# A depthwise convolution and its LayerNorm, reordered over two output buffers

**Profile.** The page is one execution under the profiler, slowest core; times in us unless marked ns, Lnnn a source line. Parts: engine busy times, 40 slices in busy tenths (PEclk is TensorE's granted clock), DMA queues, the critical chain, the costliest instruction groups (busy, mean ns, idle before and its releaser), DMA issues.

```text
span 3903.3 us, 50462 instructions; the slowest of 8 cores (3875.4 to 3903.3 us)
## 1 busy us (share of the span) xinstructions
PE 3097.3 (79%) x18346; PEld 1532.5 (39%) x18346; DVE 1159.2 (30%) x2406; ACT 1229.8 (32%) x2294; POOL 150.8 (4%) x289
## 2 busy tenths in 40 slices
PE   9497769898996956989895975898896976988930
PEld 9343335333443523533353532443353533423420
DVE  0603310244334241024435143014435041044222
ACT  0312231455331223135632123135532223155001
POOL 0000000000000000000000000000000000000000
PEclk9998779867997977986797986996797987967965
DMA  3540033211684102321086400431176403411734
GB/s 50 157 81 2 1 56 52 38 17 17 143 195 92 18 1 47 60 38 17 17 185 152 87 2 1 85 55 17 22 174 142 87 2 54 75 22 28 184 105 112
DMA packets 175698, 262.31 MB, mean 67 GB/s; under 512 B 14880, under 2 KB 104800, under 8 KB 174944
## 3 DMA queue, kind: packets, MB, share of 16 engines
q0 software_dynamic: 42832, 134.40, 21.5%
q1 hardware_dynamic: 132624, 124.70, 10.5%
HBM read 339.33 MB, written 54.10 MB: 101 GB/s over the span
## 4 chain that ended last, share of the span: by engine, by line
PE 65%; ACT 10%; DMA 10%; DVE 10%; issue 4%; SPq 1%; ACTq 0%; DVEq 0%; POOL 0%; POOLq 0%
PE ps L391 65%; ACT zt L391 7%; DVE zt L391 6%; DMA xscr<-zt 5%; DMA zt<-xscr 3%; DVE hT L391 2%; ACT L391 2%; DMA zt<-xT 1%; DVE gy L391 1%; SPq L394 1%; DMA ring<-w_in_r 1%; ACT hT L391 0%; ACT gy L391 0%; ACTq L1045 0%; DMA ring<-w_mkv_r 0%
## 5 line engine op out<-in xcount | busy, mean ns | idle before, releaser
L391 PE MATMUL ps<-hT,ring 128*128 128x384 bf16 (+3 forms) x6848 | 1437.7, 363 | 65.3 <-DMA ring<-w_in_r 38.4
L391 PE MATMUL ps<-zt 128*128 128x512 bf16 (+8 forms) x2612 | 673.9, 388 | 106.7 <-DVE zt L391 51.9
L391 PEld LDWEIGHTS ps<-hT,ring 128*128 128x128 bf16 x6848 | 481.5, 99 | 465.8 <-issue 135.3
L391 PE MATMUL ps<-gy,ring 128*128 128x384 bf16 (+3 forms) x2816 | 569.1, 354 | 2.6 <-DVE zt L391 2.4
L391 ACT ACTIVATE zt<-ps 128x512 bf16<-128x512 f32 (+11 forms) x658 | 291.1, 486 | 752.7 <-PE ps L391 655.8
L391 DVE TENSOR_TENSOR zt<-ps,zt 128x512 f32<-128x512 f32 (+9 forms) x468 | 278.8, 605 | 765.0 <-PE ps L391 604.1
L391 PEld LDWEIGHTS ps<-zt 128*128 128x128 bf16 (+5 forms) x2612 | 290.3, 140 | 447.3 <-issue 325.4
L391 PE MATMUL ps<-hsT,ring 128*128 128x16 bf16 x2432 | 426.4, 175 | 4.1 <-DVE zt L391 4.1
L391 PEld LDWEIGHTS ps<-hsT,ring 128*128 128x128 bf16 x2432 | 243.6, 100 | 320.7 <-issue 51.4
L391 ACT ACTIVATE zt<-zt 64x512 f32<-64x512 f32 (+9 forms) x506 | 311.9, 618 | 160.5 <-DMA zt<-xscr 109.2
L391 ACT ACT_TABLE_LOAD x117 | 150.1, 1283 | 637.2 <-PE ps L391 581.4
(11 more groups left out here) (93 smaller groups left out, 1277.5 us busy)
## 6 DMA issues: line engine op xcount, KB each, us to landing
ring<-w_in_r POOLq DMA_DIRECT2D x152, 512.0 KB, 5.4
ring<-w_out_r POOLq DMA_DIRECT2D x64, 512.0 KB, 6.5
xscr<-zt SPq DMA_DIRECT2D x128, 256.0 KB, 6.1
zt<-xscr SPq DMA_DIRECT2D x96, 256.0 KB, 6.2
ring<-w_mkv_r POOLq DMA_DIRECT2D x32, 512.0 KB, 8.7
zt<-xT SPq DMA_DIRECT2D x12, 1024.0 KB, 5.9
zt<-memT SPq DMA_DIRECT2D x8, 1024.0 KB, 9.1
zt<-xT SPq DMA_DIRECT2D x32, 256.0 KB, 7.5
```

The costliest lines, as they stand in the source:

```text
L391: return T.op(eng, (lambda e: getattr(e, meth)(*args, **kw)), r=tuple(r), w=tuple(w))
```

**Timings so far.**

| | before |
|---|---|
| time, median of 3 | 3899.86 us (3896.27 to 4095.46) |
| the profiled execution | 3904.87 us, span 3903.3 us |
| PE busy | 3097.3 us (79%) |
| VectorE busy | 1159.2 us (30%) |
| ScalarE busy | 1229.8 us (32%) |
| chain that ended last | PE 65%, ACT 10%, DMA 10%, DVE 10% |
| 384 matmuls of the pointwise projection | 69.3 us busy, 185.8 us idle before them, for ScalarE |
| 44 builds of `dg` | 187.5 us busy, 4288 ns each |

**Reference program.**

```python
h = rms_norm(x, norm_g)
z = h @ w_in                       # split into a_val, a_glu, a_gate, and the parts of B and C
u = a_val * jax.nn.sigmoid(a_glu)  # 512 channels
conv_in = jnp.concatenate([conv_left, u], axis=1)
c = causal_dwconv(conv_in, conv_w, conv_b)          # width 31, each channel by itself
c = jax.nn.silu(layer_norm(c, conv_ln_g, conv_ln_b))  # over the 512 channels of a frame
c = c @ w_pw + b_pw
y_a = c * jax.nn.silu(a_gate)
# group B: sliding-window attention, group C: attention to 256 memory tokens
y = jnp.concatenate([y_a, y_b, y_c], axis=-1) @ w_out
x = x + y
```

**Change tried.** The convolution of a group becomes one function and its LayerNorm another. The convolution's output gets a second buffer, and the convolution of group g+1 is recorded before the LayerNorm of group g. To make room, the square, the mean, the variance and the projection's temporary move over the buffer of the sigmoid (`sg32`), with a further barrier between the input projections and the first group. The barrier itself changes from a `nop` to a small activation.

```diff
+    barscr = sb("barscr", [1, 16], F32)
     def phase_barrier():
-        T.op("act", (lambda e: e.nop(nofuse=True)), r=(), w=ZA)
+        T.op("act", (lambda e: e.activation(out=barscr[0:1, 0:8], in_=barscr[0:1, 8:16], func=AF.Copy)), r=(), w=ZA)
...
+    I("dve", "memset", (), ZA, barscr[:], 0.0)
...
-        cvo = cz.get([128, 4, 528], F32)
+        cvos = [cz.get([128, 4, 528], F32) for _ in range(2)]
         LT = 256
         cbb = cz.get([128, 4, LT], BF16)
-        sqb = cz.get([128, 4, LT], BF16)
-        m32 = cz.get([128, LT], F32)
-        var = cz.get([128, LT], F32)
-        pw32 = cz.get([128, LT], F32)
+        cza = Carver()
+        cza.off = 4 * TW * 2
+        sqb = cza.get([128, 4, LT], BF16)
+        m32 = cza.get([128, LT], F32)
+        var = cza.get([128, LT], F32)
+        pw32 = cza.get([128, LT], F32)
...
         ck("A1_%d" % l)
+        phase_barrier()
         groups = [[t] for t in tiles_main[:-1]] + [tiles_main[-1:] + [("s", 16)]]
-        for grp in groups:
+        def conv_stage(gi):
+            grp = groups[gi]
+            cvo = cvos[gi % 2]
+            cid = ("cvo", gi % 2)
...
-                    I("act", "activation", (P(b), "par") + ZA, ("cvo",), out=cvo[:, c, gc:gc + n], in_=psb[b][:, 0:n],
+                    I("act", "activation", (P(b), "par") + ZA, (cid,), out=cvo[:, c, gc:gc + n], in_=psb[b][:, 0:n],
...
+        def ln_stage(gi):
+            grp = groups[gi]
+            cvo = cvos[gi % 2]
+            cid = ("cvo", gi % 2)
...
+        conv_stage(0)
+        for gi in range(len(groups)):
+            if gi + 1 < len(groups):
+                conv_stage(gi + 1)
+            ln_stage(gi)
```

More of the change, by code:

```diff
@@ L566, in _build_body @@
         dg_rr = [0]
-        cvo = cz.get([128, 4, 528], F32)
+        cvos = [cz.get([128, 4, 528], F32) for _ in range(2)]
         LT = 256
         cbb = cz.get([128, 4, LT], BF16)
-        sqb = cz.get([128, 4, LT], BF16)
-        m32 = cz.get([128, LT], F32)
-        var = cz.get([128, LT], F32)
-        pw32 = cz.get([128, LT], F32)
+        sg_off = cz.off
+        cza = Carver()
[4 more added lines that the diff above has]
+        pw32 = cza.get([128, LT], F32)
+        assert cza.off <= 4 * TW * 2 + (TW + 16) * 4
         for c in range(4):
@@ L608, in _build_body, with gcols_of @@
         ck("A1_%d" % l)
+        phase_barrier()
         groups = [[t] for t in tiles_main[:-1]] + [tiles_main[-1:] + [("s", 16)]]
-        for grp in groups:
+        def gcols_of(grp):
             col = 0
-            gcols = []
+            res = []
             for (t0, n) in grp:
-                gcols.append(col)
+                res.append(col)
                 col += n
+            return res
+        def conv_stage(gi):
+            grp = groups[gi]
+            cvo = cvos[gi % 2]
+            cid = ("cvo", gi % 2)
+            gcols = gcols_of(grp)
             for c in range(4):
@@ L639, in _build_body @@
                     cs = gc + s0
-                    I("dve", "tensor_copy", ("cvo",) + ZA, ("cbb",), out=cbb[:, :, 0:sn], in_=cvo[:, :, cs:cs + sn])
-                    I("act", "activation", ("cvo",) + ZA, ("sqb",), out=sqb[:, :, 0:sn], in_=cvo[:, :, cs:cs + sn], func=AF.Square)
+                    I("dve", "tensor_copy", (cid,) + ZA, ("cbb",), out=cbb[:, :, 0:sn], in_=cvo[:, :, cs:cs + sn])
+                    I("act", "activation", (cid,) + ZA, ("sqb",), out=sqb[:, :, 0:sn], in_=cvo[:, :, cs:cs + sn], func=AF.Square)
                     bm, bq_ = nbank(), nbank()
@@ L654, in _build_body @@
                     I("act", "activation", ("var",) + ZA, ("var",), out=var[:, 0:sn], in_=var[:, 0:sn], func=AF.Exp, scale=-0.5)
-                    I("dve", "tensor_tensor", ("cvo", "m32") + ZA, ("cvo",), out=cvo[:, :, cs:cs + sn], in0=cvo[:, :, cs:cs + sn],
+                    I("dve", "tensor_tensor", (cid, "m32") + ZA, (cid,), out=cvo[:, :, cs:cs + sn], in0=cvo[:, :, cs:cs + sn],
                       in1=m32[:, 0:sn].unsqueeze(1).to_broadcast([128, 4, sn]), op=ALU.subtract)
-                    I("dve", "tensor_tensor", ("cvo", "var") + ZA, ("cvo",), out=cvo[:, :, cs:cs + sn], in0=cvo[:, :, cs:cs + sn],
+                    I("dve", "tensor_tensor", (cid, "var") + ZA, (cid,), out=cvo[:, :, cs:cs + sn], in0=cvo[:, :, cs:cs + sn],
                       in1=var[:, 0:sn].unsqueeze(1).to_broadcast([128, 4, sn]), op=ALU.mult)
                     for c in range(4):
-                        I("act", "activation", ("cvo", "par") + ZA, ("cbb",), out=cbb[:, c, 0:sn], in_=cvo[:, c, cs:cs + sn],
+                        I("act", "activation", (cid, "par") + ZA, ("cbb",), out=cbb[:, c, 0:sn], in_=cvo[:, c, cs:cs + sn],
                           func=AF.Silu, bias=P_[:, 40 + c:41 + c], scale=P_[:, 36 + c:37 + c])
```

**Forecast.** The prediction took the tensor engine's filter matmuls, alternating with waits for serial LayerNorm chains, to set the convolution's time. Terms 4 × 9 + 4 + 4 − 34 gave about 10 us more: 3908 us, 8 times in 10 between 3890 and 3928.

**After the run.** New time over old: 1.0031, so close to no change.

The changed kernel takes 1.0031 times the time of the kernel before (95% interval 1.0017 to 1.0044), about 12 us more: 3907.8 to 3914.6 us, against 3895.1 to 3901.5 before (3894.8 to 3907.3 in the runs taken beside the experiments). In many executions the cores of one die run at a lower granted clock and the kernel takes some per cent longer; all numbers from here on are of executions without that, or of the cores of a die without it.

The account below looks back on a forecast made before the run.

Parts of the forecast that it names:

- the LayerNorm chains: Convolution stretch: serial ScalarE and VectorE chains all stay exposed, 8.57 us idle before one pointwise projection; the new order touches them little.
- One wait for filter tables: Before the second group's filters: one table wait and its slow restart go per layer, 8.6 us, four times about 34 us.
- The new barrier: Between gate projection and first filters: late tables start the filters 7.2 us later on a slow clock, 9 us per layer.
- The third layer: Its first group is 128 frames wide; four builds in a row outlast its matmuls, estimated 4 us more.
- Adjacent LayerNorms and barriers as activations: LayerNorms recorded next to each other and barriers that are now real activations add some 4 us.
- the two large terms: Per layer: the removed table wait, about 34 us less in all, and the new barrier, 4 × 9 us more.
- the two of 4 us: 4 us more for builds in the third layer; some 4 us more for adjacent LayerNorms and barriers as activations.

**Why the prediction was right.**

The main cause: the two halves of the change pay for each other. The new order alone takes 28 us off (3860.0 us against 3888.0, in the median span of a die's cores, averaged over dies), and the barrier that its buffers were given puts 39 us back (3898.9). The measured ratio of 1.0031 (1.0017 to 1.0044), about 12 us, is the difference. Below, the stretch is the time from the end of a layer's projections to its last pointwise projection, averaged over the cores.

- The prediction held that the LayerNorm chains are touched little, since the LayerNorm of a group stands as one block behind all filter matmuls of the next. Right: PE sat idle for 185.8 us before the pointwise projections before the change and 181.1 after, and for 50.9 and 53.4 us before the matmuls of the means. Of the chain at the first group's LayerNorm only the cast moves under the filters (at 380.25 us in the first layer). The first four matmuls of the means then follow the filters without a wait, and the square still waits behind the next group's last eviction (390.03 us after 389.44).
- One wait for filter tables was to go per layer, with its slow restart: 8.6 us, 34 in all. Right: with the new order and without the new barrier, the stretches of the four layers became 32.4 us shorter. Of these, 23.8 are idle time before filter matmuls (52.7 us in four layers before, 28.9 then). In the third layer, whose first group is 128 frames wide, the gain was 5.0 us, in the others 8.4 to 10.2.
- The new barrier was to hold the first tables back until the last gate eviction, so that the filters start 7.2 us later and on a slow clock: 9 us per layer. Right: the first layer showed 7.07 us idle and 2.65 us more in the first block, and with the barrier taken out of the changed kernel the stretches were 37.5 us shorter, 9.4 per layer. With the first two tables built ahead of the barrier they lost 21.3 us of that, so more than half lies in the late tables and what follows from them; the rest is the barrier's own wait of some 2.7 us, on most cores with a restart at half the clock.
- The third layer was to cost 4 us more, because four table builds in a row outlast the matmuls of the 128-frame group. The builds do outlast them, 4.29 us against 1.90 for a block, but in the kernel before as well, where the last two of the four blocks waited 2.30 us each. The layer does come out worst, +2.8 us against +0.1 to +1.2 in the others, and yet the barrier is cheapest there (171.0 − 163.2 = 7.8 us, 9.6 to 10.3 in the others): what is small there is the gain of the new order. Only in the old order did the same barrier cost more in the third layer, 8.8 us against 6.2 to 7.5.
- Adjacent LayerNorms and barriers as activations were to add some 4 us. With the old barriers as activations alone the kernel took 0.999 times its time (0.9962 to 1.0017), so that part of the term is not seen. Adjacent LayerNorms were not tried alone; whatever they cost is already inside the 32.4 us. The new barrier's form is not free: as a `nop`, in the old order, it left PE idle for 5.54 us, as an activation for 7.07.
- Of the rise of 10.9 us in the median spans (3888.0 to 3898.9) the stretches hold 5.1. In the profiled executions the part between the second and the third layer's stretch was 4.0 us longer and the one before it 2.3, beside a spread of 2 to 5 us among the cores. The cause of this remainder of 5.8 us stays open; the changed kernel with `nop` barriers was not tried. That a forecast of about 10 us met some 12 is therefore in part luck: the two large terms hold, the two of 4 us were not found as described, and the open remainder stands in their place.

**What to carry to other kernels.**

Recording one stage ahead hid here mainly work that would have waited in another engine's queue: the table builds, 23.8 us of waiting. The serial chain of the LayerNorm stayed exposed, since it is recorded as one block and each engine takes its work in order; recording independent matmuls inside it is what would be left to try, and no run here did. When a reordering needs room and a barrier is put in for it, look at what ran ahead under the old order: here two table builds. Let only the operation that reuses the buffer wait, by the buffer's name: that alone was worth some 39 us of the 3899 in this kernel.

**What the runs showed of the hardware.**

A `nop` of ScalarE with a semaphore behind it did not wait for the activations ahead of it. In the kernel before with the new barrier as a `nop`, VectorE started at 329.92 us, when the first of four evictions, begun at 329.76, had not ended; the last ended at 331.30. In the changed kernel the activation in the same place started behind the last eviction, at 334.71 us, and VectorE at 335.01, after both had ended. The Trainium skill shows the same with a matmul and a nop of TensorE in "PSUM — Partial Sum Buffer", section "Engine vs sequencer instructions": the sequencer executes a nop once earlier instructions are dispatched, not completed. This trace agrees for ScalarE, by the 1.4 us between 329.92 and 331.30.

A gap in the matmuls was followed by a restart at the lower clock level (1.2 GHz). After 7.07 us, in the first layer of the changed kernel, all eight cores started at a granted clock of 0.50. After 2.68 us, with the first tables built ahead of the barrier, seven of eight started at 0.50 to 0.55 and needed 6.7 to 7.0 us from the first matmul of the first filter block to its eviction; the eighth stayed at 1.00 and needed 5.36. The kernel before, without a gap, needed 5.37. The runs do not show what set the eighth core apart.
